# Hybrid attention encoder on eight cores: the first pair's keys and values projected tile by tile

## The chip, the cores and the metric

The kernel runs on all eight cores of one Trainium2 chip. Every core runs the same program on its own data and exchanges nothing with the others. The metric is the device time in microseconds of the slowest core.

## The reference

One encoder layer with two groups of heads is applied to two request groups, a prompt of 8192 tokens and four samples of 2048 tokens (model width 2048, 16 meta tokens ahead of each sequence, head size 128):

```
u = rms_norm(h, norm_w) @ w_in
qa, ka, va, za, qb, kb, vb, zb = split(u)
qa, ka = rope(rms_norm(qa)), rope(rms_norm(ka))            # 8 query heads, 2 key/value heads
ya = global_gqa(qa, ka, va) * silu(za)                      # every token sees all keys
qb, kb = rms_norm(qb), rms_norm(kb)                         # 8 heads
yb = neighbourhood_attention(qb, kb, vb, rpb) * silu(zb)    # 8 x 16 window, bias, meta tokens
y  = h + concat(ya, yb) @ w_out
```

Each core computes 1024 query tokens of the prompt, then 1024 of a sample.

## The kernel before

`make_plan` writes one list of steps with all counts that semaphores will have; five programs, one for each engine's queue, then walk the list and issue what is theirs, so the order of the list is the order in each queue. `pipe(items, stages)` is a software pipeline written out by hand: in its turn t each stage with offset d handles item t-d, in the order in which the stages are named.

The prompt's sequence ("p") begins with 13 tiles of 128 tokens (12 slots and the meta tile). `norms` loads each (SP, two float32 buffers `xf`), takes its sum of squares and scale on ScalarE (L636 to L640), scales it into `xb` on VectorE (L714), transposes it with 16 TensorE instructions (L870) and evicts it times the norm gains into `xnT` (L756, VectorE). A refill of `xf` waits for the scaling of the tile that held the buffer; the square of tile x waits for the transposes of tile x-2, as both use `xb`.

`bproj(seq, hp)` is a generator that projects one pair of neighbourhood heads, hp of 4: 13 tiles of keys (to `KBT`), 13 of values (`VBE`), 8 of queries (`QTB`), 8 of gates (`ZGB`). Each projection, called `pj`, is 16 matmuls of 256 columns with one weight group in `ws` (L895); two PSUM banks alternate. Keys and queries then go through `ev` (eviction on VectorE, L768), `kst` (sums of squares and scale on ScalarE, L653 to L657), `qtok` (norm, two VectorE instructions, L793), `qtr` (two TensorE transposes, L902) and `qcp` (copy to the destination, VectorE, L814). Values have only the eviction (L771), gates one on ScalarE (L666). A weight group is 2 MB in HBM and 1 MB in SBUF; GpSimd's queue loads and converts it (L569) into one of two `ws` buffers, and `next_w` issues the next group's load when a group is first used, behind a wait for all projections planned so far.

In the first stage the norms loop and the generator are interleaved: from turn 4 on, each turn of `norms` is followed by one turn of `bproj`. Thus K0 to K11 are projected while tiles arrive; K12, all 13 V, 8 Q and 8 Z follow. Then comes the neighbourhood attention of pair 0 (`battn`, scores on L909), into which pair 1's projections are woven. The table of biases for the window, `rpbt`, is loaded in turn 6, and pair 0's `BIAS` once all tiles are scaled, as it takes the place of `xf`. `wkv`, the weights of the global keys and values, is loaded into the memory of `OGA` when the first `bproj` has ended.

Of the kernel before, what the change touches and what calls it, by code (L numbers as in the profile page):

```python
# [7 lines left out]
BF16 = mybir.dt.bfloat16  # L8
# [41 lines left out]
def pipe(items, stages):  # L50
    n = len(items)
    for t in range(n + max(d for d, _ in stages)):
        for d, fn in stages:
            if 0 <= t - d < n:
                fn(items[t - d])
        yield
# [7 lines left out]
def make_plan():  # L64
    P = Plan()
    groups = []
# [4 lines left out]
    loaded = []  # L71
# [3 lines left out]
    def cast(g):  # L75
        P.add("cast", {"g": g}, dcast=16)
        cast_at[g] = P.get("dcast")

    def issue():
        if len(loaded) < len(groups):  # L80
            i = len(loaded) % 2
            g = groups[len(loaded)]
            P.add("wl", {"g": g, "slot": i, "cast": cast_at.get(g)}, **{f"dw{i}": 16})
            loaded.append((i, P.get(f"dw{i}")))

    used = [0]

    def next_w(g):
        while len(loaded) < used[0] + 2 and len(loaded) < len(groups):
            issue()  # L90
        assert groups[used[0]] == g
        used[0] += 1
        return loaded[used[0] - 1]

    issue()
    xT = {}

# [26 lines left out]
    def pj(it):  # L124
        if it.get("first"):
            it["grp"]["w"] = next_w(it["grp"]["g"])
        it["pu"] = P.num("u") % 2
        P.add("pj", {**it, "w": it["grp"]["w"], "xT": xT.get(it.get("slot"))}, proj=1)
        it["proj"] = P.get("proj")
# [55 lines left out]
    r_free = [{}]  # L185
    free = {"sc": [0, 0], "pv": [0, 0], "xtr": [0, 0], "pr": [(0, 0), (0, 0)]}

    def bproj(seq, hp):
        P.add("ones_b", {"hp": hp, "pv_at": P.get("pv")})
        own, n = seq["own"], seq["slots"]  # L190
        items = []
        for name, g, slots in (("KBT", G_KB, list(range(n)) + [META]), ("VBE", G_VB, list(range(n)) + [META]),
                               ("QTB", G_QB, range(own, own + 8)), ("ZGB", G_ZB, range(own, own + 8))):
            grp = {"g": g + hp}
            for i, slot in enumerate(slots):
                items.append({"dst": name, "slot": slot, "grp": grp, "first": i == 0, "hp": hp, "j": i if name[0] in "QZ" else slot,
                              "what": {"K": "qk", "Q": "qk", "V": "v", "Z": "z"}[name[0]], "g": {"K": 3, "Q": 2}.get(name[0], 0) if name[0] in "KQ" else None,
                              "sc_free": free["sc"][hp % 2], "pv_free": free["pv"][hp % 2], "xtr_free": free["xtr"][hp % 2]})
        yield from pipe(items, [(3, qtr), (0, pj), (1, ev), (1, kst), (2, qtok), (3, qcp)])

    def bias(seq, hp):
        P.add("bias", {"hp": hp, "tag": seq["tag"], "ncls": seq["ncls"], "pr": free["pr"][hp % 2], "out": marks["out"]}, **{f"dbias{hp % 2}": 16})

    def battn(seq, hp, gen, inside, after):
        items = [{"b": b, "hl": hl, "hp": hp, "cls": seq["cls"][b], "kts": [META] + seq["kts"][b], "q": b} for b in range(8) for hl in range(2)]
        ready = {"dbias": P.get(f"dbias{hp % 2}"), "tcp": P.get("tcp"), "z": (P.get("ev0"), P.get("ev1"))}
        pv0 = P.get("pv")
        for n, it in enumerate(items):
            it.update(ready)
            it["pv_free"] = pv0 + max(0, n - 2)  # L210

        def bs(it):
            it["pair"] = P.num("pair") % 2
            it["i"] = P.num("b")
            P.add("bs", it, sc=1)
            it["sc"] = P.get("sc")

        def badd(it):
            P.add("badd", it, **{f"pr{it['pair']}": 1})
            it["add"] = (f"pr{it['pair']}", P.get(f"pr{it['pair']}"))  # L220

        def bexp(it):
            P.add("bexp", it, bex=1)
            it["bex"] = P.get("bex")

        def bpv(it):
            P.add("bpv", it, pv=1)
            it["pv"] = P.get("pv")

        def bfin(it):  # L230
            P.add("bfin", it, rl=1, og=1)

        done = 0
        for n, _ in enumerate(pipe(items, [(0, bs), (0, badd), (0, bexp), (1, bpv), (1, bfin)])):
            want = min(inside, (n + 1) * inside // 16)
            for _ in range(want - done):
                next(gen, None)
            done = want
        for _ in range(after):
            next(gen, None)  # L240
        free["sc"][hp % 2], free["pv"][hp % 2] = P.get("sc"), P.get("pv")
        free["pr"][hp % 2] = (P.get("pr0"), P.get("pr1"))
        o = {"src": "ZGB", "hp": hp, "pair": P.num("pair") % 2, "pfree": marks["out"]}
        P.add("tr", {**o, "og": P.get("og")}, xtr=1)
        o["xtr"] = P.get("xtr")
        P.add("trev", o, **{f"pr{o['pair']}": 1})
        free["xtr"][hp % 2] = P.get("xtr")
# [81 lines left out]
    def norms(seq):  # L329
        slots = list(range(seq["slots"])) + ([META] if seq["tag"] == "p" else [])  # L330
        items = [{"src": (seq["tag"], s), "slot": s, "pfree": marks["aproj"]} for s in slots]
        yield from pipe(items, [(0, load), (3, tr), (3, trev), (2, sc), (1, sq)])

    for seq in SEQS:
        p = seq["tag"] == "p"
        gen = bproj(seq, 0)
        if p:
            for i, _ in enumerate(norms(seq)):
                if i == 6:
                    P.add("rpb", {}, dcr=16)  # L340
                if i >= 4:
                    next(gen)
        bias(seq, 0)
        for _ in gen:
            pass
        if p:
            P.add("wkv", {}, dwk=16)
            P.add("shift", {}, sh=4)
        n = seq["slots"] + 1
        for hp in range(3):  # L350
            bias(seq, hp + 1)
            gen = bproj(seq, hp + 1)
            battn(seq, hp, gen, 2 * n + 8, 2)
            for _ in gen:
                pass
            if p and hp == 1:
                P.add("wsc", {}, wsc=1)
        P.add("qrld", {"tag": seq["tag"], "row_free": P.get("proj")}, dqr=16)
        r_free[0] = dict(P.cnt)
        gen = kvphase(seq)  # L360
        battn(seq, 3, gen, 17, 0)
        for _ in gen:
            pass
        for _ in aproj(seq):
            pass
        marks["aproj"] = P.get("proj")
        aattn(seq)
        if seq["tag"] == "p":
            P.add("wkv", {}, dwk=16)
            gen = norms(SEQS[1])  # L370
        else:
            gen = iter(())
        for i, _ in enumerate(outproj(seq)):
            if i % 4 == 3:
                next(gen, None)
        for _ in gen:
            pass
        marks["out"] = P.get("proj")
    return P


def build_program():
    P = make_plan()
    nc = bass.Bass("TRN2", target_bir_lowering=False)
    es = contextlib.ExitStack()
# [19 lines left out]
    with es:  # L405
# [3 lines left out]
        def place(name, shape, dt, offset=None):  # L409
            size = int(np.prod(shape[1:])) * (4 if dt == F32 else 2)  # L410
            if offset is None:
                offset = cursor[0]
                cursor[0] += (size + 31) // 32 * 32
            return nc.alloc_sbuf_tensor_at(name, list(shape), dt, offset=offset)

        def area(size):
            cursor[0] += (size + 31) // 32 * 32
            return cursor[0] - (size + 31) // 32 * 32
# [12 lines left out]
        ws = [place(f"ws{i}", [128, 16, 256], BF16) for i in range(2)]  # L431
# [4 lines left out]
        o_og = area(16384)  # L436
        OGA = place("OGA", [128, 8, 1024], BF16, o_og)
        wkv = place("wkv", [128, 16, 512], BF16, o_og)
        o_x = area(24576)
        xf = [place(f"xf{i}", [128, D], F32, o_x + 8192 * i) for i in range(2)]  # L440
        xb = [place(f"xb{i}", [128, D], BF16, o_x + 16384 + 4096 * i) for i in range(2)]
# [30 lines left out]

        names = ["dcast", "dcr", "sh", "wsc", "dqr", "gq", "dc", "dcp", "ini", "iniA", "dwk", "xst", "xb", "xtr", "pr0", "pr1", "pr2", "proj", "ev0", "ev1", "vev", "qst", "qp", "qr",
                 "qt", "ttr", "tcp", "sc", "bex", "pv", "rl", "og", "asc", "oev"]
        names += [f"{n}{i}" for n in ("dxf", "dw", "dbias") for i in range(2)] + [f"{n}{i}" for n in ("drope", "dxr", "dout") for i in range(4)]
        sem = {n: es.enter_context(nc.semaphore(n)) for n in names}

        class Engine:
# [585 lines left out]
```

## Time and profile before

| | |
|---|---|
| median of 2 runs | 2458.18 us (2457.6 to 2458.76) |
| the profiled execution | 2462.89 us, span of its slowest core (core 5) 2461.8 us |
| spans of the eight cores | 2446.5 to 2461.8 us, granted clock 0.983 to 0.987 |
| TensorE busy | 2240.5 us, 91% |
| VectorE, ScalarE, GpSimd busy | 1020.6, 1473.1, 458.2 us |

The profile is of one execution. Busy time counts instructions at work; matmuls overlap, so 16 that each last 0.27 us together last 1.9 us. The granted clock is 1.00 at 2.4 GHz and 0.50 at 1.2 GHz.

### The profile page before, as it was taken

How to read it: one execution, taken by the hardware profiler on the slowest of the kernel's cores; microseconds unless marked ns; L12 is line 12 of the kernel's file. 1: busy time of each engine (PE TensorE's matmuls, PEld its weight loads, DVE VectorE, ACT ScalarE, POOL GpSimd, SP SyncE). 2: the span in 40 equal slices, each digit the busy share in tenths (PEclk: the TensorE clock that was granted, in tenths of full speed). 3: DMA queues.
4: the chain of work that ended last, by engine and by line, in shares of the span. 5: the costliest groups of instructions: out<-in, count | busy, mean ns of one | idle time of the engine just before them, and what ended most of it. 6: DMA issues, size and time to landing. Idle time of an engine off the chain costs nothing.

```text
span 2461.8 us, 58570 instructions; the slowest of 8 cores (2446.5 to 2461.8 us)
## 1 busy us (share of the span) xinstructions
PE 2240.5 (91%) x20964; PEld 1647.0 (67%) x20964; DVE 1020.6 (41%) x2265; ACT 1473.1 (60%) x3245; POOL 458.2 (19%) x713
## 2 busy tenths in 40 slices
PE   4799999799998999999999996799998898999999
PEld 3688888555554785555555566688877755775588
DVE  4654555587777710000000013434555466502222
ACT  3453454687886529999999962125345464459800
POOL 0000000167777710000000000000000056500000
PEclk9999999899999999999999999999999999999999
DMA  7563342566675333333343328642212131110056
GB/s 209 134 119 60 61 85 37 183 226 237 237 245 165 63 70 69 70 70 70 70 78 70 61 53 267 220 134 72 72 53 72 61 106 61 70 52 2 10 175 194
DMA packets 77340, 268.40 MB, mean 109 GB/s; under 512 B 8960, under 2 KB 54272, under 8 KB 54400
## 3 DMA queue, kind: packets, MB, share of 16 engines
q0 software_dynamic: 12336, 117.48, 22.1%
q1 hardware_dynamic: 46288, 130.38, 16.4%
q10 hardware_dynamic: 18432, 16.79, 2.0%
q8 instruction: 174, 2.85, 0.5%
q14 instruction: 110, 0.90, 0.1%
HBM read 324.42 MB, written 50.33 MB: 152 GB/s over the span
## 4 chain that ended last, share of the span: by engine, by line
PE 65%; DMA 13%; DVE 8%; issue 6%; ACT 6%; POOL 1%; DVEq 1%; ACTq 0%; SPq 0%; POOLq 0%
PE psB L895 17%; PE psA L895 16%; PE psB L945 14%; PE psA L932 11%; DMA xf<-xall 6%; ACT xb L636 3%; DMA y<-ysb 3%; DVE xb L714 2%; DMA xf<-xloc_p 2%; PE psA L870 2%; PE psA L909 1%; DMA ws<-w_grp 1%; PE psB L902 1%; DMA xres<-xloc_p 1%; PE psA L921 1%
## 5 line engine op out<-in xcount | busy, mean ns | idle before, releaser
L681 ACT ACTIVATE PT<-psA,negc 128x1024 bf16<-128x1024 f32 x640 | 650.1, 1194 | 5.8 <-PE psA L932 3.4
L945 PEld LDWEIGHTS psB<-VAE,PT 128*128 128x128 bf16 (+1 forms) x5248 | 314.3, 97 | 275.5 <-issue 253.7
L895 PE MATMUL psA<-ws,xnT 128*128 128x256 bf16 x3584 | 434.8, 275 | 2.2 <-issue 0.5
L895 PE MATMUL psB<-ws,xnT 128*128 128x256 bf16 x3584 | 431.2, 274 | 2.6 <-DMA ws<-w_grp 2.2
L945 PE MATMUL psB<-VAE,PT 128*128 128x129 bf16 (+1 forms) x5248 | 405.6, 219 | 19.8 <-DVE OE L839 12.6
L932 PE MATMUL psA<-QTA,KAT 128*128 128x512 bf16 (+1 forms) x1312 | 392.6, 379 | 0.6 <-ACT OGA L666 0.6
L895 PEld LDWEIGHTS psA<-ws,xnT 128*128 128x128 bf16 x3584 | 345.6, 99 | 51.3 <-issue 9.3
L895 PEld LDWEIGHTS psB<-ws,xnT 128*128 128x128 bf16 x3584 | 343.8, 98 | 44.3 <-issue 4.2
L839 DVE COPY OE<-psB 128x516 f32<-128x516 f32 x32 | 22.2, 695 | 705.7 <-PE psB L945 705.7
L653 ACT ACTIVATE junk<-wk 128x128 bf16<-128x128 f32 x612 | 184.6, 302 | 198.0 <-DVE wk L768 189.3
L636 ACT ACTIVATE xb<-xf 128x2048 bf16<-128x2048 f32 x94 | 179.7, 1911 | 166.2 <-DMA xf<-xloc_s 41.8
L673 ACT ACTIVATE PTB<-SB,negc 128x768 bf16<-128x768 f32 (+1 forms) x128 | 117.7, 923 | 219.7 <-DVE SB L822 219.6
L822 DVE TENSOR_TENSOR SB<-psA,BIAS 128x768 f32<-128x768 f32 (+1 forms) x128 | 120.1, 939 | 205.4 <-PE psA L909 205.4
L870 PE MATMUL psA<-identb,xb 128*128 128x128 bf16 x1504 | 104.1, 225 | 62.8 <-DVE xb L714 62.4
L569 POOL DMA_DIRECT2D ws<-wbf x39 | 21.9, 561 | 741.5 <-PE psB L895 393.0
L714 DVE TENSOR_SCALAR xb<-xf,st 128x2048 bf16<-128x2048 f32 x94 | 122.0, 1298 | 83.1 <-ACT st L640 83.1
L895 PE MATMUL psB<-wkv,xnT 128*128 128x512 bf16 x656 | 149.8, 382 | 0.2
L870 PEld LDWEIGHTS psA<-identb,xb 128*128 128x128 bf16 x1504 | 92.2, 101 | 85.7 <-issue 80.8
L895 PE MATMUL psA<-wkv,xnT 128*128 128x512 bf16 x656 | 148.2, 379 | 0.2
L902 PE MATMUL psB<-identb,qt 128*128 128x128 bf16 x612 | 84.5, 220 | 60.8 <-DVE KBT L814 22.4
L606 POOL TENSOR_TENSOR wxg<-wk,gt 128x256 f32<-128x256 f32 x82 | 100.2, 1222 | 156.9 <-ACT wk L645 154.5
L793 DVE SCALAR_TENSOR_TENSOR qt<-wk,wst,gt 128x128 bf16<-128x128 f32 x320 | 97.3, 345 | 43.6 <-ACT wst L657 43.4
(96 smaller groups left out, 2562.9 us busy)
## 6 DMA issues: line engine op xcount, KB each, us to landing
xf<-xall SPq DMA_DIRECT2D x64, 1024.0 KB, 5.4
ws<-wbf POOLq DMA_DIRECT2D x39, 1024.0 KB, 5.7
wbf<-w_grp POOLq DMA_DIRECT2D x32, 1024.0 KB, 8.1
ws<-w_grp POOLq DMA_DIRECT2D x25, 1024.0 KB, 8.5
y<-ysb ACTq DMA_DIRECT2D x128, 128.0 KB, 5.2
xf<-xloc_p SPq DMA_DIRECT2D x14, 1024.0 KB, 6.3
xf<-xloc_s SPq DMA_DIRECT2D x10, 1024.0 KB, 7.6
rope<-rope_p SPq DMA_DIRECT2D x65, 128.0 KB, 5.3
```

What stands on the lines that cost most here:

```text
L606: POOL.tensor_tensor(out=heads(wxg[b][:]), in0=heads(wk[k][:]), in1=gt[:, s["g"], :].unsqueeze(1).broadcast_to([128, 2, 128]), op=ALU.mult ...
L636: ACTE.activation(out=xb[i][:], in_=xf[i][:], func=ACT.Square, accum_out=st[i][:, 0:1]).then_inc(sem["xst"], 1)
L653: ACTE.activation(out=junk[:, hs], in_=wk[k][:, hs], func=ACT.Square, accum_out=w[:, h:h + 1]).then_inc(sem["qst"], 1)
L673: ACTE.activation(out=(PTB3 if s["hp"] == 3 else PTB)[s["i"] % 3][:, 0:n], in_=(SB3 if s["hp"] == 3 else SB)[s["i"] % 2][:, 0:n], func=ACT ...
L681: ACTE.activation(out=PT[p][:].rearrange("p (a n) -> p a n", a=2), in_=psA[:, 2 * pr:2 * pr + 2, :], func=ACT.Exp, bias=negc[:, 0:1]).then ...
L714: DVE.tensor_scalar(out=xb[i][:], in0=xf[i][:], scalar1=st[i][:, 2:3], scalar2=None, op0=ALU.mult).then_inc(sem["xb"], 1)
L822: DVE.tensor_tensor(out=(SB3 if s["hp"] == 3 else SB)[i % 2][:, 0:n], in0=pair_f(s["pair"])[:, 0:n], in1=BIAS[s["hp"] % 2][:, s["cls"], s[ ...
L870: ins = PE.transpose(out=pair_bf(p)[:, c * 128:(c + 1) * 128], in_=blk, identity=identb[:])
L895: ins = PE.matmul(proj_bank(pu)[:, 0:n], lhsT=lhs, rhs=w[:, c, :], start=(c == 0), stop=(c == 15))
L902: ins = PE.transpose(out=psT[:, h * 128:(h + 1) * 128], in_=qt[s["k"] % 2][:, h * 128:(h + 1) * 128], identity=identb[:])
L932: ins = PE.matmul(psA[:m, 2 * p + i, :], lhsT=KAT[:, g, c * 128:c * 128 + m], rhs=QTA[:, s["h"], s["qc"] * 512:(s["qc"] + 1) * 512], start ...
L945: ins = PE.matmul(pso(j), lhsT=pt[:m, i * 512 + j * 128:i * 512 + (j + 1) * 128], rhs=VAE[:m, vpos(s, c), g, 0:129], start=(s["u"] == 0 an ...
```

## The change

For the prompt's first head pair the generator's items are reordered: K0, V0, K1, V1, ..., K12, V12, then Q and Z. The norms loop takes two turns of the generator for each of its own. Both first weight groups are issued ahead of the loop, and the two others (queries, gates) in turn 8, into two further buffers `ws2` and `ws3`, which lie in the memory of `OGA` and are used only for these. `hold` keeps `next_w` from issuing loads until then. From the fifth group on the loads alternate between the two old buffers as before. The other head pairs and the sample's sequence keep their order.

```
     def issue():
         if len(loaded) < len(groups):
-            i = len(loaded) % 2
+            i = len(loaded) % (4 if len(loaded) < 4 else 2)
...
     def next_w(g):
-        while len(loaded) < used[0] + 2 and len(loaded) < len(groups):
+        while not hold[0] and len(loaded) < used[0] + 2 and len(loaded) < len(groups):
             issue()
...
+    issue()
     issue()
...
-    def bproj(seq, hp):
+    def bproj(seq, hp, by_tile=False):
...
+        if by_tile:
+            n = seq["slots"] + 1
+            items = [it for pair in zip(items[:n], items[n:2 * n]) for it in pair] + items[2 * n:]
         yield from pipe(items, [(3, qtr), (0, pj), (1, ev), (1, kst), (2, qtok), (3, qcp)])
...
-        gen = bproj(seq, 0)
+        gen = bproj(seq, 0, p)
         if p:
             for i, _ in enumerate(norms(seq)):
                 if i == 6:
                     P.add("rpb", {}, dcr=16)
+                if i == 8:
+                    issue()
+                    issue()
+                    hold[0] = False
                 if i >= 4:
+                    next(gen)
                     next(gen)
...
         wkv = place("wkv", [128, 16, 512], BF16, o_og)
+        ws += [place(f"ws{i}", [128, 16, 256], BF16, o_og + 8192 * (i - 2)) for i in (2, 3)]
```

## Rows read from the trace of the kernel before

**Rows 1.** The page: the span, and TensorE's busy tenths in 40 slices.
```profile
span 2461.8 us, 58570 instructions; the slowest of 8 cores (2446.5 to 2461.8 us)
...
PE   4799999799998999999999996799998898999999
```

**Rows 2.** Busy time by stretch, core 5: PE, PEld, DVE, ACT, POOL, granted clock, DMA share, GB/s.
```profile
60.00:70.00 10.00, 4.82 (x36) 3.88 (x35) 4.63 (x7) 6.76 (x19) 0.00 (x0) 0.67 0.60 215
...
80.00:90.00 10.00, 6.84 (x72) 5.19 (x70) 9.49 (x13) 7.37 (x22) 0.00 (x0) 1.00 0.42 157
...
100.00:120.00 20.00, 20.00 (x187) 17.94 (x186) 5.73 (x16) 0.49 (x2) 0.00 (x0) 1.00 0.60 103
```

**Rows 3.** Timeline of core 5, one step of the tile stretch: start, duration, engine, work.
```profile
77.21 1.05 PE L870 MATMUL psA<-identb,xb 128*128 128x128 bf16 x16 [1.60 <-DVE xb L714]
...
78.27 0.27 PE L902 MATMUL psB<-identb,qt 128*128 128x128 bf16 x2
78.38 2.29 DVE L756 TENSOR_TENSOR xnT<-psA,normw 128x2048 bf16<-128x2048 bf16 x1 [0.26 <-PE psA L870]
...
78.51 1.91 PE L895 MATMUL psA<-ws,xnT 128*128 128x256 bf16 x16
...
80.58 1.28 DVE L714 TENSOR_SCALAR xb<-xf,st 128x2048 bf16<-128x2048 f32 x1
...
81.78 0.42 DVE L768 COPY wk<-psB 128x256 f32<-128x256 f32 x1
...
82.01 1.05 PE L870 MATMUL psA<-identb,xb 128*128 128x128 bf16 x16 [1.59 <-DVE xb L714]
...
82.11 0.60 DVE L793 SCALAR_TENSOR_TENSOR qt<-wk,wst,gt 128x128 bf16<-128x128 f32 x2
```

**Rows 4.** Timeline of core 5: tile 12's transposes, V12, Q0 (cut by the window), first scores.
```profile
91.59 1.05 PE L870 MATMUL psA<-identb,xb 128*128 128x128 bf16 x16 [1.60 <-DVE xb L714]
...
119.58 1.91 PE L895 MATMUL psB<-ws,xnT 128*128 128x256 bf16 x16
121.33 0.93 PE L895 MATMUL psA<-ws,xnT 128*128 128x256 bf16 x7
...
150.47 0.50 PE L909 MATMUL psA<-QTB,KBT 128*128 128x128 bf16 x6
```

**Rows 5.** Timeline of core 5, the first steps: K0, tile 2's transposes, an eviction, tile 3's.
```profile
29.29 3.62 PE L895 MATMUL psA<-ws,xnT 128*128 128x256 bf16 x16
...
34.94 1.05 PE L870 MATMUL psA<-identb,xb 128*128 128x128 bf16 x16 [2.02 <-DVE xb L714]
...
39.50 0.42 DVE L768 COPY wk<-psA 128x256 f32<-128x256 f32 x1
...
39.73 1.35 PE L870 MATMUL psA<-identb,xb 128*128 128x128 bf16 x16 [1.99 <-DVE xb L714]
```

**Rows 6.** Waits to 100 us; then times to landing of first ws, all ws, xf, rpbt.
```profile
ACT xb L636 <- DMA xf<-xloc_p: 32.6, 12, 7.2
...
DMA to landing us min/median/max: 19.3/23.4/27.5
DMA to landing us min/median/max: 9.1/16.8/33.8
DMA to landing us min/median/max: 4.8/6.6/20.9
DMA to landing us min/median/max: 12.7/12.7/12.7
```

**Rows 7.** Timelines of cores 0, 2 and 4: transposes and a projection behind pauses.
```profile
88.90 1.05 PE L870 MATMUL psA<-identb,xb 128*128 128x128 bf16 x16 [2.91 <-DVE xb L714]
...
90.19 3.35 PE L895 MATMUL psB<-ws,xnT 128*128 128x256 bf16 x16
...
88.93 1.46 PE L870 MATMUL psA<-identb,xb 128*128 128x128 bf16 x16 [2.42 <-DVE xb L714]
...
83.67 1.05 PE L870 MATMUL psA<-identb,xb 128*128 128x128 bf16 x16 [2.16 <-DVE xb L714]
```

More of the change, by code:

```diff
@@ L77, in cast @@
         cast_at[g] = P.get("dcast")
+    hold = [True]
     def issue():
         if len(loaded) < len(groups):
-            i = len(loaded) % 2
+            i = len(loaded) % (4 if len(loaded) < 4 else 2)
             g = groups[len(loaded)]
@@ L88, in next_w @@
     def next_w(g):
-        while len(loaded) < used[0] + 2 and len(loaded) < len(groups):
+        while not hold[0] and len(loaded) < used[0] + 2 and len(loaded) < len(groups):
             issue()
@@ L93, in next_w @@
         return loaded[used[0] - 1]
+    issue()
     issue()
@@ L186, in make_plan, with bproj @@
     free = {"sc": [0, 0], "pv": [0, 0], "xtr": [0, 0], "pr": [(0, 0), (0, 0)]}
-    def bproj(seq, hp):
+    def bproj(seq, hp, by_tile=False):
         P.add("ones_b", {"hp": hp, "pv_at": P.get("pv")})
@@ L198, in bproj @@
                               "sc_free": free["sc"][hp % 2], "pv_free": free["pv"][hp % 2], "xtr_free": free["xtr"][hp % 2]})
+        if by_tile:
+            n = seq["slots"] + 1
+            items = [it for pair in zip(items[:n], items[n:2 * n]) for it in pair] + items[2 * n:]
         yield from pipe(items, [(3, qtr), (0, pj), (1, ev), (1, kst), (2, qtok), (3, qcp)])
@@ L335, in make_plan @@
         p = seq["tag"] == "p"
-        gen = bproj(seq, 0)
+        gen = bproj(seq, 0, p)
         if p:
@@ L340, in make_plan @@
                     P.add("rpb", {}, dcr=16)
+                if i == 8:
+                    issue()
+                    issue()
+                    hold[0] = False
                 if i >= 4:
+                    next(gen)
                     next(gen)
@@ L438, in build_program @@
         wkv = place("wkv", [128, 16, 512], BF16, o_og)
+        ws += [place(f"ws{i}", [128, 16, 256], BF16, o_og + 8192 * (i - 2)) for i in (2, 3)]
         o_x = area(24576)
@@ L474, in build_program @@
                  "qt", "ttr", "tcp", "sc", "bex", "pv", "rl", "og", "asc", "oev"]
-        names += [f"{n}{i}" for n in ("dxf", "dw", "dbias") for i in range(2)] + [f"{n}{i}" for n in ("drope", "dxr", "dout") for i in range(4)]
+        names += [f"{n}{i}" for n in ("dxf", "dbias") for i in range(2)] + [f"{n}{i}" for n in ("drope", "dxr", "dout", "dw") for i in range(4)]
         sem = {n: es.enter_context(nc.semaphore(n)) for n in names}
```

## The prediction, made before the changed kernel ran

> **What bounds the kernel now.** I started from the page: TensorE is busy for 91% of the span, and the slices show where it is not [rows 1]. The first 61.5 us slice has TensorE at 4 tenths and the second at 7; the next five are at 9. The change works only at this start, in the stage that loads and normalizes 13 tiles of the prompt and projects the first head pair, so the rest of the kernel matters only as something that is shifted. Cores exchange nothing, and the first scores of pair 0 [rows 4] close the stage on each core: what the stage gains or loses before them arrives at the end one to one, unless something later is waiting for an event that does not move with it.
>
> The table of stretches then splits the stage in two [rows 2]. From 80 to 90 us, with tiles arriving, TensorE is busy 6.84 of 10 us and VectorE 9.49. From 100 to 120 us, where all V projections but the first stand, TensorE is busy for 20 of 20 us. So the change takes 12 of 13 projections (V0 to V11) from a dense stretch and puts them beside the tiles. The room there is about 3 us in 10 by the busy share, and the question is whether it can be used in the order in which the engines must work.
>
> The timeline of one steady step says what bounds the tile stretch [rows 3]. A step of the norms pipe is, on TensorE: 16 transposes of tile i-3 (77.21), two transposes of a finished K (78.27), one K projection (78.51). On VectorE: the eviction with the norm gains (L756, 78.38), the scaling of the next tile (L714, 80.58), the K eviction (L768, 81.78), the head norm (L793, 82.11), the copy to KBT (L814). The next step's transposes begin at 82.01, 4.80 after the last. VectorE is almost never idle, and TensorE waits only 1.59 us a step, for L714. A second loop, a tile buffer freed by L714, its refill, then the square on ScalarE, is as long: ScalarE waited 12 times for a tile, 32.6 us in all [rows 6]. What makes 4.80 us possible is slack in the queues: the qtr of K(m) waits for a qtok issued a whole step earlier, so TensorE goes from the transposes straight into its projection.
>
> **The change part by part.** *Weights at the start.* VB is now issued beside KB ahead of the loop. The plan before also issued it at once (its wait is for zero projections), and the two rows at the start show both leaving from 2.2 us on, landing after 19.3 to 27.5 us [rows 6]. V0 needs its group at about 32.9, after K0's end [rows 5]. Cost nothing; covered by K0, and if VB were 3 us late, 3 us.
>
> *Interleaving, two generator steps per norms step.* This halves the distance, in norms steps, between the stages of `pipe`. With items K(m), V(m), K(m+1), ..., one norms step now queues, on TensorE: 16 transposes, pj K(m), qtr K(m-1), pj V(m). On VectorE: L756, L714, ev V(m-1), qtok K(m-1), ev K(m), qcp K(m-1). So qtr K(m-1) waits for a qtok of the *same* step, which VectorE's order places behind L756 and L714, and behind that waiting qtr stand pj V(m) and then the next step's 16 transposes, for which the next L756 waits. The loop closes through both engines. Its length from the rows of one step [rows 3]: transposes to L756 1.17 (77.21 to 78.38); L756 to L714 2.20 (to 80.58); L714 to the eviction 1.20 (to 81.78); eviction to qtok 0.33 (to 82.11); qtok 0.60; signal to TensorE 0.15 (L714 ends 81.86, transposes 82.01); qtr to projection 0.24 (78.27 to 78.51); projection 1.75 (V12 to Q0, 119.58 to 121.33 [rows 4]). Sum 7.64 us a step in place of 4.80. In it TensorE works for about 4.9 us and stands idle in one piece between the end of K(m), 1.05 + 1.8 = 2.9 after the transposes begin, and the qtr at 5.65: some 2.7 us.
>
> *Where it starts.* Tile 2's transposes stay at 34.94, since they wait for L714 of tile 2 and V0 fits between K0's end at 32.9 and that time [rows 5]. In that step VectorE reaches the eviction at 39.50, qtok at 39.83 to 40.43, qtr 40.58, V1 40.82, next transposes 42.57 against 39.73 before: the same 7.6 us again. Tiles 2 to 12 are ten steps. Before they took 91.59 - 34.94 = 56.65 us, the slow stretch of tile arrival included; after, 10 x 7.64 = 76.4: **+19.8 us**. The twelve extra evictions of V (0.42 us each on VectorE) are within that loop, one per step.
>
> *What is removed behind.* From tile 12's transposes to Q0 there were 29.74 us (91.59 to 121.33 [rows 4]). After: V11 starts 1.17 + 2.20 + 0.33 + 0.60 + 0.15 + 0.24 = 4.7 behind them (no L714 is left), K12 6.45, qtr K11 8.2, V12 8.45, Q0 at 10.2: **-19.5 us**. From Q0 on, 121.33 to 150.47, nothing changes. At full clock the two cancel: +0.3 us.
>
> *The clock.* The granted clock of this stretch is 0.67 to 1.00 [rows 2], so it changes between its two levels, 2.4 and 1.2 GHz. The rows after a pause show when: pauses of 1.60, 2.02 and 2.16 us were followed by fast transposes (1.05 us for 16), one of 1.99 by partly slow ones (1.35), and those of 2.42 and 2.91 by slow work (transposes of 1.46 on one core, a projection of 3.35 instead of 1.91 on the other) [rows 3, 5, 7]. After the change each step has a pause near 2.7 us, longer than the usual 1.6, and what stands behind it is qtr, pj V and the transposes, all on the loop. One fall costs 3.35 - 1.91 = 1.4 us by core 0's row, 1.7 by K0 (3.62 - 1.91) [rows 5]; I take 1.5 in each of ten steps: **+15 us**. The bounds: none (0) if the pauses fall well, and 2.7 us a step if the projection takes K0's 1.7 more and the transposes twice their 1.05, at 1.2 for 2.4 GHz, +27.
> The Trainium skill ("TensorE: Matmul & The Clock Gate", A second HAM failure mode: psum-queue depth-cycling) tells of a kernel whose TensorE micro-idles between matmul groups and so swings between both clock levels. It speaks against this change; with it every step pays and the time is the forecast's, while on the reading that more projections keep TensorE warm the sum is the full-clock one.
>
> *Two weight loads moved early (QB, ZB, slots 2 and 3).* On the Pool queue they wait for eight projections, V3, at about 61 us (34.94, two steps of 9, and 8); behind them there stands only the BIAS load, which waits for the last L714 anyway. They take DMA time beside tile loads. A tile load of 6.6 us median then stretches to 12 to 15, by the 12.7 us that the rpb load took and the groups' 9.1 to 33.8 [rows 6]. A tile's refill leaves at 4.6 in its step and its square must begin only two steps on: 2 x 9 - 4 = 14 us, so this is covered; without cover 3 to 6 us once. The same room swallows the stall that rpb causes now, which is why I count the ten steps at the loop's pace and add nothing for arrival. The Trainium skill ("DMA: Bandwidth & Descriptors", Queues, rings and completion order) has each DMA engine round-robin between queue rows packet by packet; by it a tile load shares rather than queues behind both groups, about the doubled time.
> In return QB and ZB need not be ready later; they were hidden before, so this gives 0. KB of pair 1 is still issued at Z0, VB, wkv and BIAS as before relative to the end: 0.
>
> **The sum.** +19.8 - 19.5 + 15 = +15 us. Against the profiled execution, 2462.9 us (span 2461.8 and 1.1 around it), that is 2478; this execution lies 4.7 above the median 2458.2, so the median becomes **2473 us**.
>
> **The rivals.** (1) *Same loop, full clock.* The pauses rarely cost: 0 to +6, about 2460. For it: 2.16 us pauses passed [rows 7]. Against: 2.42 and 2.91 did not.
> (2) *It does what it says.* If the V projections fitted into the tile steps with only VectorE's 0.42 us added, the steps would take 56.65 + 10 x 0.42 = 61 us and 19.5 would vanish behind: about -15, 2443. TensorE's 1.6 us of pause nearly holds a 1.75 us projection, which speaks for it. The queue order written out above speaks against: it decides as soon as qtr is waiting for a qtok behind L714 of its own step.
> (3) *Slow throughout, with tile loads late.* All ten steps at the slow pace (+27) and one or two late tiles (+3 to +6): about 2489. It decides if after each pause the clock does not come back within the step, or if the QB and ZB loads hold a tile for more than 14 us.
>
> **Chances.** Forecast (+8 to +22) 0.60; rival 1 0.15; rival 2 0.08; rival 3 0.14; something outside, 0.03. The range 2455 to 2488 takes in the forecast, rival 1 and most of rival 3. A change of 2%, 49 us, is about what a measurement of this kernel can tell from no change, and none of the cases reaches it: within 2% 0.96, slower 0.03, faster 0.01.
>
> **What the changed profile should show.** Tile transposes (L870) 7.6 to 10 us apart from tile 2 on; TensorE's pause moved from ahead of the transposes to ahead of L902, released by VectorE's L793; VectorE pausing ahead of L756; granted clock below 1.00 from 40 to 120 us; ScalarE's wait for tiles much under 32.6 us; first scores near 165 us. I am wrong if L902 waits for nothing there, if projections after the pause last 1.91 us, or if the stage's end moves while the kernel's does not.

## The result, and the profile after

The changed kernel took 2478.85 us in the median (before, in the runs beside it, 2461.02). The ratio to the kernel before is **1.0066, 95% interval 1.0053 to 1.0079**: 16 us slower (13 to 19). Executions far above these medians, of either kernel, are left out of this and every other ratio here. The profiled execution took 2481.59 us, its slowest core 2480.5.

Where the change is, in the first two slices of the page (61 to 62 us each), TensorE is at 4 and 6 tenths where [rows 1] has 4 and 7. The digits that differ further on say little by themselves, as all that follows is shifted against the slices.

```profile
span 2480.5 us, 58569 instructions; the slowest of 8 cores (2460.5 to 2480.5 us)
...
PE   4698999799999899999999997799998898999999
```

The timeline of the slowest core (2), two steps of the tile stretch, answers to [rows 3]; L882 is now the line of the transposes (was L870), L907 of the projections, L914 of qtr, L768 of the eviction into `xnT`, L726 of the scaling, L783 of the V eviction, L805 of qtok.

```profile
95.78 0.27 PE L914 MATMUL psB<-identb,qt 128*128 128x128 bf16 x2 [2.96 <-DVE qt L805]
...
95.90 1.91 PE L907 MATMUL psB<-ws,xnT 128*128 128x256 bf16 x16
...
97.65 1.06 PE L882 MATMUL psA<-identb,xb 128*128 128x128 bf16 x16
...
98.54 1.91 PE L907 MATMUL psA<-ws,xnT 128*128 128x256 bf16 x16
98.81 2.29 DVE L768 TENSOR_TENSOR xnT<-psA,normw 128x2048 bf16<-128x2048 bf16 x1 [2.37 <-PE psA L882]
...
101.02 1.28 DVE L726 TENSOR_SCALAR xb<-xf,st 128x2048 bf16<-128x2048 f32 x1
...
102.21 0.42 DVE L783 CAST VBE<-psB 128x256 bf16<-128x256 f32 x1
...
102.55 0.60 DVE L805 SCALAR_TENSOR_TENSOR qt<-wk,wst,gt 128x128 bf16<-128x128 f32 x2
...
103.41 0.27 PE L914 MATMUL psB<-identb,qt 128*128 128x128 bf16 x2 [2.96 <-DVE qt L805]
103.53 2.91 PE L907 MATMUL psB<-ws,xnT 128*128 128x256 bf16 x16
106.24 1.75 PE L882 MATMUL psA<-identb,xb 128*128 128x128 bf16 x16
```

Read it around the loop: transposes at 97.65, L768 at 98.81, L726 at 101.02, L783 at 102.21, L805 at 102.55, qtr at 103.41 after a pause of 2.96 us. From qtr to qtr are 7.63 us. TensorE and VectorE each wait once a step for the other (2.96 and 2.37 us), where before TensorE waited 1.59 us and VectorE 0.26 [rows 3]. The projection at 95.90 is fast and the one at 103.53, behind the same pause, is slow.

The waits of the same core up to 130 us (engine, whom it waits for, us in total, times, longest):

```profile
ACT xb L648 <- DMA xf<-xloc_p: 43.8, 10, 11.0
DVE xnT L768 <- PE psA L882: 38.9, 13, 4.5
...
PE psB L914 <- DVE qt L805: 34.4, 11, 6.2
...
PE psA L882 <- DVE xb L726: 26.0, 3, 15.2
```

TensorE's wait has moved from the transposes to qtr. One wait is longer than the others: 6.2 us there, 11.0 on ScalarE. The timeline shows what it is, the load of tile 8, issued at 64.73, squared only at 80.70; L726, L805 and qtr follow late.

```profile
64.73 0.33 SPq L545 DMA_DIRECT2D xf<-xloc_p  x1
...
80.70 1.91 ACT L648 ACTIVATE xb<-xf 128x2048 bf16<-128x2048 f32 x1 [11.02 <-DMA xf<-xloc_p]
...
83.49 1.29 DVE L726 TENSOR_SCALAR xb<-xf,st 128x2048 bf16<-128x2048 f32 x1 [3.12 <-ACT st L652]
...
85.89 0.37 PE L914 MATMUL psB<-identb,qt 128*128 128x128 bf16 x2 [6.17 <-DVE qt L805]
```

Between these the two weight groups were on their way: issued at 60.7 on GpSimd's queue, landing after 12.1 and 21.9 us, while the tile took 15.8 (median before 6.6 [rows 6]). Busy time by stretch, against [rows 2]:

```profile
80.00:90.00 10.00, 4.11 (x23) 3.08 (x24) 3.14 (x7) 7.27 (x20) 0.00 (x0) 0.69 0.72 212
90.00:100.00 10.00, 7.04 (x77) 6.30 (x76) 6.15 (x8) 3.69 (x10) 0.00 (x0) 0.97 0.34 111
...
130.00:150.00 20.00, 20.00 (x193) 17.91 (x192) 11.01 (x37) 10.09 (x52) 0.53 (x1) 1.00 0.12 21
```

VectorE fell from 9.49 us in 10 to 6.15. TensorE, at 7.04, is hardly busier than the 6.84 of before, though it now has two projections a step. The last line is the dense stretch behind the tiles, at full clock as before.

To compare kernels I read two marks on all eight cores: the starts of the transposes of each tile, and the first scores of pair 0. The columns of the table are means over the cores, us: tile 2 to tile 12 (ten steps), tile 12 to the first scores, and the first scores.

| kernel | ten steps | to scores | first scores | ratio of time to before, 95% |
|---|---|---|---|---|
| before | 55.8 | 59.0 | 149.6 | 1 |
| changed | 87.6 | 39.7 | 161.8 | 1.0066 (1.0053 to 1.0079) |
| late_w | 83.8 | 39.4 | 158.6 | 1.0038 (1.0026 to 1.0050) |
| fill | 82.7 | 40.7 | 159.4 | 1.0065 (1.0043 to 1.0086) |
| late_fill | 76.3 | 40.7 | 152.6 | 1.0049 (1.0026 to 1.0072) |
| slots4 | 67.2 | 58.9 | 161.5 | 1.0051 (1.0033 to 1.0068) |
| late_qtr4 | 71.3 | 38.8 | 145.1 | 0.9972 (0.9951 to 0.9992) |
| slack | 68.5 | 37.7 | 141.4 | 0.9957 (0.9940 to 0.9975) |
| slack_w10_rpb | 63.5 | 37.9 | 136.7 | 0.9932 (0.9916 to 0.9948) |
| slack_late | 58.6 | 37.8 | 131.7 | 0.9923 (0.9905 to 0.9941) |
| slack_late_rpb | 52.4 | 39.5 | 126.9 | 0.9897 (0.9881 to 0.9913) |
| before_rpb | 51.4 | 59.3 | 146.0 | 0.9977 (0.9966 to 0.9987) |

### The profile page after: what moved, and what is told of

Read it like the earlier page. It is cut to its first block, busy times and chain, and to the rows that moved or that the text cites. A ratio compares the mean times of both kernels' runs of the same rounds, so it can differ in the third digit from the quotient of the medians.

```text
span 2480.5 us, 58569 instructions; the slowest of 8 cores (2460.5 to 2480.5 us)
## 1 busy us (share of the span) xinstructions
PE 2241.7 (90%) x20964; PEld 1650.4 (67%) x20964; DVE 1019.7 (41%) x2265; ACT 1471.5 (59%) x3245; POOL 459.3 (19%) x713
## 4 chain that ended last, share of the span: by engine, by line
PE 65%; DMA 11%; DVE 8%; issue 7%; ACT 7%; POOL 1%; DVEq 1%; ACTq 0%; SPq 0%; POOLq 0%
PE psB L907 18%; PE psA L907 17%; PE psB L957 14%; PE psA L944 11%; DMA xf<-xall 5%; ACT xb L648 4%; DVE xb L726 2%; DMA y<-ysb 2%; PE psA L882 2%; DMA xf<-xloc_p 2%; DMA ws<-w_grp 1%; PE psB L914 1%; PE psA L921 1%; DVE qt L805 1%; DVE OE L851 1%
## 5 line engine op out<-in xcount | busy, mean ns | idle before, releaser
L907 PE MATMUL psB<-ws,xnT 128*128 128x256 bf16 x3584 | 437.7, 276 | 3.0 <-DMA ws<-w_grp 2.9
L907 PE MATMUL psA<-ws,xnT 128*128 128x256 bf16 x3584 | 430.2, 273 | 2.5 <-issue 0.5
L907 PEld LDWEIGHTS psB<-ws,xnT 128*128 128x128 bf16 x3584 | 346.3, 99 | 46.9 <-issue 4.2
L907 PEld LDWEIGHTS psA<-ws,xnT 128*128 128x128 bf16 x3584 | 342.9, 98 | 50.0 <-issue 10.1
L914 PE MATMUL psB<-identb,qt 128*128 128x128 bf16 x612 | 84.0, 219 | 94.1 <-DVE qt L805 37.9
L726 DVE TENSOR_SCALAR xb<-xf,st 128x2048 bf16<-128x2048 f32 x94 | 121.5, 1293 | 76.3 <-ACT st L652 76.3
L907 PE MATMUL psB<-wkv,xnT 128*128 128x512 bf16 x656 | 150.1, 382 | 0.1
L907 PE MATMUL psA<-wkv,xnT 128*128 128x512 bf16 x656 | 149.0, 380 | 0.1
L882 PE MATMUL psA<-identb,xb 128*128 128x128 bf16 x1504 | 105.9, 227 | 41.7 <-DVE xb L726 41.2
L882 PEld LDWEIGHTS psA<-identb,xb 128*128 128x128 bf16 x1504 | 95.3, 102 | 62.4 <-issue 56.2
L914 PEld LDWEIGHTS psB<-identb,qt 128*128 128x128 bf16 x612 | 45.8, 97 | 128.6 <-issue 125.7
```

The source lines that it names most:

```text
L726: DVE.tensor_scalar(out=xb[i][:], in0=xf[i][:], scalar1=st[i][:, 2:3], scalar2=None, op0=ALU.mult).then_inc(sem["xb"], 1)
L882: ins = PE.transpose(out=pair_bf(p)[:, c * 128:(c + 1) * 128], in_=blk, identity=identb[:])
L907: ins = PE.matmul(proj_bank(pu)[:, 0:n], lhsT=lhs, rhs=w[:, c, :], start=(c == 0), stop=(c == 15))
L914: ins = PE.transpose(out=psT[:, h * 128:(h + 1) * 128], in_=qt[s["k"] % 2][:, h * 128:(h + 1) * 128], identity=identb[:])
```

## The experiments

**late_w: the two early loads put behind the last tile load.**

```
-                if i == 8:
+                if i == 13:
                     issue()
                     issue()
```

> The changed kernel with the loads of QB and ZB issued in turn 13 of the norms loop instead of turn 8, so behind the last tile load. Mean first score of pair 0 over the eight cores was 149.6 us before and 161.8 after the change; the step to tile 8 took 12.3 to 13.4 us where the others took 7.5 to 9.0. Theory A (these loads hold tile 8's load): that step falls to 8.4, the first score to about 157.5, the time by 4 us. Rival B (rpb or another cause holds tile 8): the step stays at 12 to 13 and nothing moves.

The step to tile 8 fell from 12.8 us in the mean to 8.3, the first scores came at 158.6, the time by 7 us where I expected 4 (1.0038 for 1.0066; the intervals just miss each other). The late tile is these loads' doing and worth 3 to 4 us of the stage.

**fill: TensorE kept at work in the pause.**

```
+        def fill(it):
+            if by_tile and it["dst"] == "KBT":
+                P.add("fill", {})
-        yield from pipe(items, [(3, qtr), (0, pj), (1, ev), ...
+        yield from pipe(items, [(3, qtr), (0, pj), (0, fill), (1, ev), ...
...
+                elif kind == "fill":
+                    for _ in range(26):
+                        PE.transpose(out=psA[:, 4, :].bitcast(BF16)[:, 0:128], in_=identb[:], identity=identb[:])
```

> The changed kernel with 26 transposes of the identity into an unused PSUM bank behind each K projection, about 1.5 us of the 2.96 us pause, which nobody waits for. Theory A (the pause costs clock): no slow projection behind L902 in the steady steps, steps of 7.6 us on all cores but at tile 8, first score at about 154, the time 8 us less. Rival B (steps above 7.64 us come from something else, contention of the engines for SBUF or PSUM for example): steps stay at 8.4 in the mean, first score near 161.8 or later.

The timeline of core 0 shows the 26 transposes (L915), a pause of 1.5 us left, and fast work behind it:

```profile
46.44 1.61 PE L915 MATMUL psA<-identb 128*128 128x128 bf16 x26
49.56 0.27 PE L921 MATMUL psB<-identb,qt 128*128 128x128 bf16 x2 [1.50 <-DVE qt L809]
49.69 1.91 PE L911 MATMUL psB<-ws,xnT 128*128 128x256 bf16 x16
51.43 1.06 PE L886 MATMUL psA<-identb,xb 128*128 128x128 bf16 x16
```

But for those to tiles 8 and 9 (13.4 and 8.1 us), mean steps are 7.5 to 7.8 us: the loop's length as added up from the rows of before. The excess over it in the changed kernel (0.6 to 0.9 us a step, but for the first and the one to tile 8) is the clock's. The expectation missed three things: the step to tile 8 grew to 13.4, the first scores came at 159.4 and not at 154, and the time did not fall at all. That the step grew because faster steps reach the late tile sooner is my reading; no run shows it by itself.

**late_fill: both edits.**

> Both together: QB and ZB in turn 13, and 26 transposes in each pause. Measured so far, mean first score over eight cores: 149.6 before, 161.8 changed, 158.6 late loads alone, 159.4 filled pauses alone (its steps 7.6 but the one to tile 8 13.4). Theory A (loop of 7.64 us a step, clock, late tile are three separate terms): every step from tile 2 on at 7.6, first score at 150 to 152, the time within 3 us of before. Rival B (the terms trade against each other, a cured pause only meets the next late tile): first score stays above 156.

All ten steps last 7.53 to 7.71 us in the mean, 76.3 in sum, and the first scores come 3.0 us behind those of before. That is the loop alone, and it takes all the room that the moved projections gave. The granted clock agrees: of the stretch from 40 to 120 us on core 0, late_w has the first of these lines and late_fill, the same kernel with the pauses filled, the second.

```profile
40.00:120.00 80.00, 53.55 (x491) 45.41 (x492) 45.63 (x66) 33.47 (x96) 1.60 (x3) 0.90 0.63 161
...
40.00:120.00 80.00, 65.07 (x798) 59.64 (x799) 50.82 (x77) 35.51 (x102) 1.60 (x3) 1.00 0.65 173
```

But the kernel is 12 us slower than before (6 to 18), where I had expected it within 3. The spans say the same, 12.7 us in the mean, with 6.2 of it between the first scores and the global attention, in code that the edit does not touch. From the first scores to the end, late_fill takes 6.4 us more than late_w, and fill 5.5 more than the changed kernel. What these fillers cost later was not found, and so the two fill kernels are evidence for the steps, not for the time.

**slots4: the loads' part of the change alone, in the old order.**

```
-        gen = bproj(seq, 0, p)
+        gen = bproj(seq, 0)
...
                     next(gen)
-                    next(gen)
```

> The kernel before (K0 to K12, then V, one generator turn a step) with only the load part of the change: both first groups ahead, QB and ZB in turn 8 into two more buffers. Theory A (loads of 2 MB each hold tile loads): as a step of 4.8 us has little room for a late tile, the steps around tiles 6 to 8 grow by 4 to 9 us in sum and the first score moves from 149.6 to 154 to 158. Rival B (the loads share freely): within 1 us of before. The interleaving's own cost, by the loop through the qtr, is absent here in both: steps stay 4.8 away from the stall.

The step to tile 7 took 19.6 us in the mean (before 9.1; the others here 4.9 to 6.4). ScalarE of the slowest core:

```profile
73.90 1.91 ACT L647 ACTIVATE xb<-xf 128x2048 bf16<-128x2048 f32 x1 [16.73 <-DMA xf<-xloc_p]
```

In the old order turn 8 comes at 49 us, where rpb (issued at 45.6, there after 18.3) is still under way; in the changed kernel rpb was issued at 48.2 and there after 13.0, about when the groups left. I had put the sum at 4 to 9 us; the ten steps grew by 11.4. These loads cost three times as much here as in the changed kernel. This run alone leaves two causes, rpb beside them or the short steps; slack_w10_rpb below has the same cost with short steps and without rpb.

**late_qtr4: one tie of the loop cut.** Late loads, and an offset of 4 for qtr and qcp.

```
-        yield from pipe(items, [(3, qtr), (0, pj), (1, ev), (1, kst), (2, qtok), (3, qcp)])
+        d = 4 if by_tile else 3
+        yield from pipe(items, [(d, qtr), (0, pj), (1, ev), (1, kst), (2, qtok), (d, qcp)])
```

> The changed kernel with QB and ZB in turn 13 (first score 158.6 us, steps 8.4) and one more edit: offset 4 in place of 3 for qtr and qcp of this first pair, so that TensorE's qtr no longer waits for a qtok of its own step. What is left of the loop is pj V(m) waiting for ev V(m-1), which VectorE still has behind L768 and L726. Theory A (queue order sets the step): transposes to L768 1.17, 2.20, 1.20, eviction and signal 0.42, projection 1.75, sum 6.74 us, up to 7.4 with falls of the clock; the pause of 2.96 us ahead of L914 is gone and one of about 1.9 stands between the two projections, released by VectorE's L783; first score at 142 to 149. Rival B (the work on VectorE or DMA sets 8.4): steps stay over 8.

Timeline of core 5, one step (L908 projections, L784 the V eviction):

```profile
49.45 1.06 PE L883 MATMUL psA<-identb,xb 128*128 128x128 bf16 x16
50.34 0.28 PE L915 MATMUL psB<-identb,qt 128*128 128x128 bf16 x2
50.45 1.91 PE L908 MATMUL psA<-ws,xnT 128*128 128x256 bf16 x16
54.58 1.91 PE L908 MATMUL psB<-ws,xnT 128*128 128x256 bf16 x16 [2.21 <-DVE VBE L784]
56.32 1.06 PE L883 MATMUL psA<-identb,xb 128*128 128x128 bf16 x16
```

The step is 6.87 us where clock and tiles allow (6.74 by the sum), the wait ahead of qtr is gone, and one of 2.21 us stands where the sum put it, ahead of V's projection, released by the V eviction. One offset and the loads' turn make the changed kernel faster than before by a little: 0.9972 (0.9951 to 0.9992).

**slack: the order written by hand so that no wait stays inside a step.** Loads as in the change. The core of it, for norms turn i and m = i - 4:

```
on(tr, X, i - 3)
on(ev, V, m - 1)
on(kst, K, m - 1)
on(sq, X, i - 1)
on(trev, X, i - 3)
on(qtr, K, m - 2)
...
on(pj, K, m)
on(pj, V, m)
...
on(ev, K, m)
on(sc, X, i - 2)
on(qtok, K, m - 1)
on(qcp, K, m - 2)
```

> K and V of a tile together as in the change, same four buffers and turn 8, but the order in the queues written by hand so that nothing waits within a step: qtok of K(m-1) at the step's end, its qtr at the next step's start, ev of V(m-1) first, ev K(m) between L768 and L726. Theory A (the loop through L914 and the shared VectorE order sets the 7.64 us): steps of about 5.3 us, held once or twice by a late tile, first score at 134 to 141, the time 8 to 15 us under the kernel before. Rival B (the engines cannot hold both projections in a tile step whatever the order; TensorE needs 4.9 us and VectorE 5.3 without a gap): steps stay over 6.7 us and the first score near or above 149.6.

Steps with no late tile take 5.12 us, with both projections and all of VectorE's work in them: the engines do hold it. The first scores came at 141.4, just outside what I expected, because the step to tile 7 took 18.6 us:

```profile
54.45 1.05 PE L919 MATMUL psA<-identb,xb 128*128 128x128 bf16 x16 [0.46 <-DVE xb L763]
...
68.36 1.91 ACT L685 ACTIVATE xb<-xf 128x2048 bf16<-128x2048 f32 x1 [14.30 <-DMA xf<-xloc_p]
...
72.58 1.87 PE L919 MATMUL psA<-identb,xb 128*128 128x128 bf16 x16 [13.48 <-DVE xb L763]
```

**slack_late, slack_late_rpb and slack_w10_rpb: the loads out of the tiles' way, in three ways.** The first has QB and ZB in turn 13, the second rpb there too, the third rpb in turn 13 and the groups in turn 10.

> The hand-written order of the run called slack, QB and ZB in turn 13. In slack the steps were 5.1 us but the one to tile 7 took 18.6 and the one to tile 8 7.5. Theory A (rpb and both groups together hold tile 7; the groups are two thirds of it): the step to tile 7 falls to 9 as in the kernel before, first score at 128 to 134, the time 16 to 22 us under before. The groups may then be late themselves: Q0 waits for up to 8 us. Rival B (a step of 5.1 us leaves no room for tile loads of any kind): steps rise to 6 or more all over and the gain over slack is under 4 us.

> slack_late with the load of rpb in turn 13 too, ahead of the groups' waits on their own queue. Theory A: no step above 6 us, 4 us off the tile stretch; what is left of it depends on whether rpb and BIAS now delay QB and ZB. First score 125 to 131. Rival B: the DMA queues give the time back at Q0 or Z0, first score as in slack_late.

> The hand-written order with rpb in turn 13 (first score 126.9 us) and QB and ZB in turn 10 instead of 13. There TensorE waited about 1.6 us for ws ahead of Q1 on the slowest core. Theory A: the groups meet the last two tile loads and cost more than they return; one step near tile 10 or 11 grows by 4 to 10 us, first score at 128 to 135. Rival B: tile loads share without loss and the wait at Q1 goes, first score at 125 to 126.

In slack_late the step to tile 7 fell to 9.4 us, in slack_late_rpb to 5.1. In the latter no step from tile 2 on is over 5.7 in the mean, and it is the fastest kernel of the study, 25 us under before (0.9897). About 6 of the 25 are due to rpb's turn, which the kernel before can have as well (before_rpb, below). Its timeline on core 0:

```profile
61.74 1.05 PE L919 MATMUL psA<-identb,xb 128*128 128x128 bf16 x16 [0.47 <-DVE xb L763]
...
62.63 0.27 PE L951 MATMUL psB<-identb,qt 128*128 128x128 bf16 x2
62.74 1.91 PE L944 MATMUL psA<-ws,xnT 128*128 128x256 bf16 x16
62.90 2.29 DVE L805 TENSOR_TENSOR xnT<-psA,normw 128x2048 bf16<-128x2048 bf16 x1 [0.26 <-PE psA L919]
...
64.49 1.91 PE L944 MATMUL psB<-ws,xnT 128*128 128x256 bf16 x16
...
66.86 1.05 PE L919 MATMUL psA<-identb,xb 128*128 128x128 bf16 x16 [0.46 <-DVE xb L763]
```

Compare with the changed kernel's step: the same five pieces of TensorE work, 5.12 us apart instead of 7.63, and a pause of 0.47. The groups in turn 10 brought one step of 14.3 us (to tile 10) for the wait of 1.6 us that they were to save. (The expectation puts this wait ahead of Q1; in slack_late_rpb's timeline it stands ahead of Q0, at 98.48 on core 7.) The ten steps grew by 11.1 us and the first scores came at 136.7, just outside the 128 to 135 expected, but by theory A. As rpb was issued only at 87.1 on core 2 there, these 11.1 us are the groups' alone, against 3.8 in the changed kernel: rpb is not needed for the high cost, and short steps, which leave a tile's load less room, are what these cases have in common.

**before_rpb: the kernel before with rpb in turn 13.**

> The kernel before with the load of rpb in turn 13 in place of turn 6, nothing else. Theory A (rpb holds tile 7's load; the step there took 9.1 us in the mean against 4.8 to 5.6 elsewhere): that step falls to about 5.2, first score from 149.6 to 145.7, time 4 us less. Rival B: the step stays, its cause is another.

The step to tile 7 fell from 9.1 to 4.9 us, the first scores to 146.0 and the time by 6 us (0.9977, interval 0.9966 to 0.9987). Core 5 of before had 9.74 us in that step; here four in a row on the slowest core:

```profile
56.46 1.05 PE L870 MATMUL psA<-identb,xb 128*128 128x128 bf16 x16 [1.53 <-DVE xb L714]
61.25 1.05 PE L870 MATMUL psA<-identb,xb 128*128 128x128 bf16 x16 [1.56 <-DVE xb L714]
66.04 1.05 PE L870 MATMUL psA<-identb,xb 128*128 128x128 bf16 x16 [1.60 <-DVE xb L714]
70.96 1.05 PE L870 MATMUL psA<-identb,xb 128*128 128x128 bf16 x16 [1.73 <-DVE xb L714]
```

## Why the prediction was right, and where its terms were not

The time, the sign and the loop that sets the step came out as forecast (2473 us and +15; measured +16, 13 to 19). Two terms of the sum did not, nor did the 0 for what follows the stage, and that the total fits so well is partly luck. Term by term:

- *The loop.* Forecast 7.64 us a step and +19.8 for ten. late_fill, with clock and tiles out of the way, has 76.3 us against the forecast 76.4, +20.5 over before's 55.8 in the mean. Cutting one tie gave 6.87 for 6.74, cutting all 5.12. Shown.
- *Removed behind tile 12.* Forecast -19.5; 59.0 to 39.7 is -19.3. Shown.
- *The clock.* Forecast +15, measured +7.5 (late_w's ten steps, 83.8, less late_fill's 76.3). The step that failed is "I take 1.5 in each of ten steps". The pause is there, even longer than forecast (2.96 for 2.7), but work behind it was slow only about every second time: on core 2, of ten pauses ahead of qtr from 39.79 to 120.31, six were followed by a slow projection (2.76 to 3.62 us; one of the six pauses was that of 6.17 us at the late tile) and four by a fast one (1.91). On all eight cores together it was 32 of the 72 pauses near 2.9 us, and each of the eight longer ones at the late tile; in late_fill, with pauses of 1.5 us, none of 80. Two rows of before, 2.42 and 2.91, were too few to say "every". The granted clock was 0.69 and 0.97 in neighbouring stretches of 10 us, so a mixture of 1.2 and 2.4 GHz in the one and nearly all 2.4 in the other. The rule of the Trainium skill ("TensorE: Matmul & The Clock Gate", A second HAM failure mode: psum-queue depth-cycling), that micro-idles between matmul groups make the clock swing, agrees with this trace.
- *QB and ZB early.* Forecast 0, "covered", with 14 us of room and a load of 12 to 15; measured +3.8 (87.6 less 83.8). The room was smaller and the load longer. L726 would have begun near 80.3 (its L768 at 78.09, and 2.20), and it begins 2.79 after the square (83.49 and 80.70); so the tile, issued at 64.73, was needed near 77.5, after 12.8 us, and was there after 15.8. I had reckoned the room with steps of 9 us, and so let one wrong term lengthen the cover of another. The Trainium skill's round-robin between queue rows ("DMA: Bandwidth & Descriptors", Queues, rings and completion order) fits in so far as the tile landed before the second group, which was issued 3.5 us ahead of it and landed after 21.9; but with two groups sharing, the load took 2.4 times its median, not twice.
- *rpb's stall swallowed.* Forecast so, and the step to tile 7 is 8.5 us in the mean, like its neighbours; in late_fill it is 7.65. Shown.
- *Nothing after the stage.* Forecast 0. The first scores moved by 12.2 us and the mean span by 15.3 (2453.0 to 2468.2). 2.4 of the 3 us arise before the global keys begin, where TensorE waits 2.2 us for `ws` in the mean over the cores instead of 1.2. The five kernels with the changed generator (changed, late_w, fill, late_fill, late_qtr4) take 314.4 to 315.6 us from the first scores to the global keys, before and the six others 310.9 to 312.8. So this part goes with the generator's new order and not with the turn of the loads; by what path was not tried.
- *The signs.* The steps, TensorE's pause ahead of qtr and VectorE's ahead of the eviction came as described; the step to tile 8 was outside 7.6 to 10. The granted clock was 0.88 from 40 to 120 us on core 2, the first scores at 161.8 where I said near 165. One sign was wrong: ScalarE's wait for tiles was to be much under 32.6 us and was 41.0 up to 100 us on core 2. Long waits there do no harm by themselves: late_fill, with no late tile, has 38.3 us on core 7.

So the sum of the stage was +12.2 where I said +15, made of a clock term twice too large and a DMA term missing. Their errors cancelled in part, and the rest behind the stage closed the gap by chance. Rival 2, that the change does what it says, is what the hand-written order reached (0.9957, 11 us under before, for the 15 of rival 2): the engines had the room, the queue order did not.

## What to carry to other kernels

When two streams are merged into one software pipeline, count stage offsets in turns of the loop that owns the queues, not in items: with two items a turn, qtok and qtr, one item apart, fell into the same turn, and a wait behind VectorE's longest work stood between TensorE's two projections. Write down, for one turn, each queue in order with what every wait needs, and add up the loop; from rows of before that gave 7.64 us, and 7.63 was measured. A transfer moved to an early, idle-looking place is free only if the loads beside it have room to last longer: here a tile's load went from 6.6 us to 15.8, and the same two loads cost 3.8 us in the changed kernel, 9.9 in the hand-written order (68.5 less 58.6), 11.1 there without rpb beside them (63.5 less 52.4) and 11.4 in the old order (67.2 less 55.8).

## What I had not expected of the hardware

The same pause of 2.96 us was followed by slow and by fast work in turn, for steps on end (32 slow of 72). And 338 idle transposes in the first 130 us cured the clock there (1.00 for 0.90), yet both kernels with them lost some 6 us later, in stretches that they leave alone. Why is open.
